# Indexer scores kept by VectorE instead of ScalarE in a decoder block with sparse attention

## The diff under test

ScalarE no longer copies the summed scores from PSUM to SBUF; VectorE does, in between its counting passes. The copies of block k+1 are dealt out over the rounds of step k (a round is up to two counting passes), ahead of the passes of their round; those of block 0 come before everything. The waits move along: for the sum of the chunk, and for the mask made from the buffer's last owner.

```diff
@@ pe_attn, use(x)
-                    at_least(e, a_sc, ch)
+                    at_least(e, v_sc, ch)
@@ act_attn, after(x)
-                if x[0] == "I" and x[3] == 3:
-                    c = x[2]
-                    ch = CH0[t] + c
-                    W = width(t, c)
-                    e.wait_ge(e_sum, ch + 1)
-                    if t >= 3 and c == 0:
-                        e.wait_ge(v_msk, MG0[t - 2])
-                    e.activation(sc[t % 3][:, 512 * c:512 * c + W], bk[6][:, 0:W], AF.Copy).then_inc(a_sc, 1)
@@ dve_attn
+            def keep_scores(t, c):
+                W = width(t, c)
+                e.wait_ge(e_sum, CH0[t] + c + 1)
+                at_least(e, v_msk, MG0[t - 2] if t >= 3 else 0)
+                e.tensor_copy(sc[t % 3][:, 512 * c:512 * c + W], bk[6][:, 0:W]).then_inc(v_sc, 1)
@@ stats_of
-                    e.wait_ge(a_sc, CH0[t] + c + 1)
+                    e.wait_ge(v_sc, CH0[t] + c + 1)
@@ dve_attn, main loop
+            for c in range(NCH[0]):
+                keep_scores(0, c)
             for k in range(NS + 1):
                 if k < NS:
                     stats_of(k)
                 first = list(range(N1[k])) if k < NS else []
                 second = list(range(N1[k - 1], NP[k - 1])) if k else []
-                for q in range(max(len(first), len(second))):
+                rounds = max(len(first), len(second))
+                chunks = NCH[k + 1] if k + 1 < NS else 0
+                for q in range(rounds):
+                    for c in range(chunks * q // rounds, chunks * (q + 1) // rounds):
+                        keep_scores(k + 1, c)
                     if q < len(second):
                         count(k - 1, second[q])
                     if q < len(first):
                         count(k, first[q])
+                for c in range(0 if rounds == 0 else chunks, chunks):
+                    keep_scores(k + 1, c)
                 if k:
                     mask(k - 1)
```

More of the change, by code:

```diff
@@ L421, in build_nc @@
         p_q, p_qi = sem("q_ready"), sem("qi_weighted")
-        e_rf, a_ring, e_sum, a_sc, e_av = (sem("ring_filled"), sem("ring_read"), sem("scores_summed"),
+        e_rf, a_ring, e_sum, v_sc, e_av = (sem("ring_filled"), sem("ring_read"), sem("scores_summed"),
                                            sem("scores_kept"), sem("av_done"))
```

## What the kernel has to compute

```python
# x (4, 4096, 1024) float32; 8 heads of 64; 8 indexer heads of 64; Q_BLOCK 128
rel = jax.nn.relu(jnp.einsum('bqhd,bsd->bqhs', qib, ki))
scores = jnp.einsum('bqhs,bqh->bqs', rel, wib).astype(jnp.float32)
scores = jnp.where(causal[None], scores, -jnp.inf)
_, idx = lax.top_k(scores, topk)                    # topk = 256
...
logits = jnp.einsum('bqhd,bqkhd->bqhk', qb, k_sel).astype(jnp.float32) * scale
p = jax.nn.softmax(logits, axis=-1).astype(v.dtype)
return jnp.einsum('bqhk,bqkhd->bqhd', p, v_sel)
```

## Where the time went without the edit

| what | value |
|---|---|
| time, median of 3 runs | 1831.97 us (1831.77 to 1836.83) |
| the profiled execution's own time | 1831.09 us |
| its span on the slowest core, core 7 | 1829.8 us |
| spans of the 8 cores | 1815.4 to 1829.8 us |
| VectorE (DVE) busy | 1068.1 us, 58% |
| ScalarE (ACT) busy | 1059.1 us, 58% |
| TensorE (PE) busy | 1412.4 us, 77% |
| GpSimd (POOL) busy | 595.0 us, 33% |

### One profiled run, no edit

One profiled execution on the slowest core, in us unless ns is written; L12 is line 12 of the kernel. 1 busy time (PEld: TensorE's weight loads), 2 busy tenths in 40 slices (PEclk: granted clock), 3 DMA queues, 4 the chain that ended last, 5 costly groups with the idle time before them and its releaser, 6 DMA issues.

```text
span 1829.8 us, 40970 instructions; the slowest of 8 cores (1815.4 to 1829.8 us)
## 1 busy us (share of the span) xinstructions
PE 1412.4 (77%) x16216; PEld 822.4 (45%) x16216; DVE 1068.1 (58%) x1306; ACT 1059.1 (58%) x1544; POOL 595.0 (33%) x1423
## 2 busy tenths in 40 slices
PE   2458898999599866777777888898537764699984
PEld 1247787888455412233333444444224443355431
DVE  4254444433365458998999998887315545442344
ACT  3226455555477578999998999998413221133322
POOL 2423333321256534321222122235551000433154
PEclk9779999999799957889888999999768876799997
DMA  8943452222334100000000000000199992679465
GB/s 132 152 102 91 93 131 84 65 66 72 108 119 118 60 27 18 10 10 7 4 10 10 2 10 10 10 10 8 30 188 242 239 242 85 138 94 109 93 202 189
DMA packets 127561, 155.21 MB, mean 85 GB/s; under 512 B 46288, under 2 KB 89552, under 8 KB 127376
## 3 DMA queue, kind: packets, MB, share of 16 engines
q0 software_dynamic: 54080, 69.21, 22.3%
q1 hardware_dynamic: 73296, 83.38, 15.3%
HBM read 146.51 MB, written 35.91 MB: 100 GB/s over the span
## 4 chain that ended last, share of the span: by engine, by line
PE 46%; DVE 15%; ACT 11%; issue 9%; POOL 7%; DMA 6%; POOLq 1%; SPq 0%; ACTq 0%; DVEq 0%
DVE s_junk L1352 8%; PE bank L1851 7%; PE bank L1086 6%; PE bank L1205 5%; PE bank L783 5%; ACT s_Eb L1280 5%; PE bank L1569 4%; PE bank L747 4%; PE bank L1209 3%; DMA s_x1g<-x_d,s_idx 3%; ACT s_Ab L1276 2%; PE bank L811 2%; DMA s_sgab<-sga_d 2%; PE bank L711 2%; PE bank L470 1%
## 5 line engine op out<-in xcount | busy, mean ns | idle before, releaser
L1352 DVE TENSOR_SCALAR_CACHE_REDUCE s_junk<-s_sc,s_point 128x1280 uint8<-128x1280 f32 (+11 forms) x198 | 500.4, 2577 | 57.1 <-POOL s_point L1427 47.1
L1280 ACT ACTIVATE s_Eb<-bank 128x1024 bf16<-128x1024 f32 x272 | 278.3, 1029 | 54.7 <-PE bank L1209 37.5
L1276 ACT ACTIVATE s_Ab<-bank 128x1024 bf16<-128x1024 f32 (+1 forms) x288 | 276.8, 994 | 7.4 <-PE bank L1197 6.9
L1205 PE MATMUL bank<-s_Mb,s_ident 128*128 128x512 bf16 x544 | 180.4, 416 | 47.0 <-ACT s_Eb L1280 30.1
L1425 POOL TENSOR_SCALAR s_flag<-s_cnt,s_Q2tab 128x1 f32<-128x1 f32 x198 | 63.3, 320 | 327.3 <-DVE s_junk L1352 325.8
L1197 PE MATMUL bank<-s_kiT,s_qiTb 64*128 64x512 bf16 (+1 forms) x576 | 123.3, 427 | 57.5 <-ACT s_Ab L1276 35.9
L1569 PE MATMUL bank<-s_wo,s_mT 128*128 128x512 bf16 x256 | 87.4, 517 | 51.9 <-DVE s_mT L1648 51.9
L1209 PEld LDWEIGHTS bank<-s_qTb,s_KT 64*128 64x128 bf16 x2176 | 65.7, 98 | 132.3 <-issue 132.3
L1086 PE MATMUL bank<-s_wA,s_hTA 128*128 128x512 bf16 (+1 forms) x768 | 125.1, 320 | 0.0
L783 PE MATMUL bank<-s_hTB,s_wB 128*128 128x128 bf16 x2048 | 121.0, 220 | 1.1 <-issue 1.1
L1236 PE MATMUL bank<-s_V,s_Eb 128*128 128x66 bf16 x2176 | 119.2, 198 | 1.9 <-ACT s_Osb L1295 1.4
(11 more groups left out here) (267 smaller groups left out, 2632.2 us busy)
## 6 DMA issues: line engine op xcount, KB each, us to landing
s_xt<-x_full SPq DMA_DIRECT2D x42, 512.0 KB, 3.7
s_gsh<-s_gT SPq DMA_DIRECT2D x256, 39.0 KB, 2.0
s_xob<-x_full SPq DMA_DIRECT2D x16, 512.0 KB, 10.0
x_d<-s_x1r SPq DMA_DIRECT2D x16, 512.0 KB, 11.3
s_W<-w_down POOLq DMA_DIRECT2D x16, 512.0 KB, 39.2
s_wB<-w_own POOLq DMA_DIRECT2D x2, 2048.0 KB, 45.9
sga_d<-s_sga_s SPq DMA_DIRECT2D x16, 256.0 KB, 2.4
mc_d<-s_mc_s SPq DMA_DIRECT2D x16, 256.0 KB, 2.3
```

What stands on the lines that cost most here:

```text
L1205: e.matmul(d[:, h, :].rearrange("p (a b) -> p a b", a=4), ident[:], Mb[:, kb, :].unsqueeze(1).to_broadcast([128, 4, 128]), start=True, sto ...
L1276: e.activation(Ab[n % 6][:, :, 0:W], pair(r)[:, :, 0:W], AF.Relu).then_inc(a_ring, 1)
L1280: e.activation(Eb[n % 3][:], pair(r), AF.Exp, scale=ATT_SCALE).then_inc(a_ring, 1)
L1352: e.tensor_scalar(junk[p][:, 0:L], sc[t % 3][:, 0:L], pt[p][:], 0.0, ALU.is_ge, ALU.add, accum_out=cnt[p][:]).then_inc(v_cnt[p], 1)
```

## On the chip

New time over old: 1.0346, so slower.

The changed kernel took 1894.72 us (median of four; 1893.09 to 1895.26 in three of them, 1994.31 in the fourth) against 1832.34 us: a ratio of 1.0346, 95% interval 1.0325 to 1.0367, so 62 us or 3.5% slower. The profiled execution took 1893.1 us, its span on the slowest core, core 3, is 1891.8 us.

A forecast was written before the change was run, and what follows sets the result against it. Attention has two nearly full chains, with VectorE becoming the limit where blocks are large: 28 us of copies plus 10 of waits, less 24 of used-up waiting, give 14 us more; shrinking blocks net nothing. Forecast 1846 us, range 1832 to 1866.

The forecast's parts named there:

- The price of a copy: VectorE in the attention stage: 692 ns per copy reading PSUM, 675 ns reading SBUF; about 48 us for 72 copies.
- VectorE's work in a step of large blocks: Attention steps of large blocks: eight copies raise VectorE's work from 58.2 to 63.7 us, making it the limit, about 2 us later.
- the count of the waits: End of large-block steps: VectorE waits for TensorE's last sums, another 1 to 2 us a step, 10 us in all.
- The waiting ahead of the statistics: VectorE in the attention stage: of 38.7 us spent waiting ahead of its statistics, about 24 us are used up.
- ScalarE's 12 us of copies: Steps where blocks shrink: ScalarE gets back 21 copies, 12 us; the later last count and mask return the 12 us.
- the strongest way to the other side: Attention stage: copies fall into VectorE's 38.7 us of waits, ScalarE's 42 us return without new stalls, about 1818 us; faster 0.13.

## Looking back

### Why the direction was right and the size four times too small

The forecast was 14 us slower (1846 us, range 1832 to 1866); it came out 62 us slower, 1894.7 us.

The main cause is a ring of waits, shown by experiment. VectorE works in order. Its copy of a chunk of scores (512 keys) waits for TensorE's sum. The first sum of the next step (a step is one query block) waits for the signs, a small tile that GpSimd makes only after the start of its threshold search. That search waits for VectorE's statistics, which stand behind VectorE's mask and last count, and these stand behind the last copy. With ScalarE doing the copies as before and VectorE keeping only the places and waits, the kernel took 1896.3 us, all of the loss. With the signs made ahead of the start of the search and the last copy moved behind the mask, and all copies still on VectorE, it took 1833.5 us (ratio to the kernel before 1.0027, interval 0.9988 to 1.0066).

That second figure flatters the change a little, as the kernel before gains from the signs too: with them made first it took 1814.5 us (ratio 0.9929, interval 0.9904 to 0.9953). Against that kernel the copies on VectorE, with both moves, still cost 17 us of the attention stage (629.7 against 612.3 us). There VectorE was busy 40 us more and idle 23 us less, so this rest goes with its added work. By this comparison some 45 of the 62 us came from the place of the copies in VectorE's order, and some 17 from their work, beyond what VectorE's idle time took up.

Point by point:

- The price of a copy was right: 692 ns was taken from the nearest read of PSUM, and the copy of 512 columns took 687 ns in the groups by form; 72 copies took 47.4 us against 48 forecast. The Trainium skill (VectorE: DVE Perf Modes, the section on the TRN2 errata) gives 120 cycles and one per column at 0.96 GHz for a copy out of PSUM, an estimate of 658 ns; the measurement is 4% above it.
- The forecast said that eight copies make VectorE's work in a step of large blocks 63.7 us and VectorE the limit, about 2 us later a step. The work was right: VectorE was busy 63.3 us in such a step, against 58.3 before. That it set the length of the step was not: the step lasted 70.0 us, with 6.7 us of waits. Only with both moves did the step last about as long as VectorE's work, 63.6 us. In the changed kernel itself the added work hid in part behind the waits: with every copy done twice, 47 us more of work, it took about 20 us longer (two runs).
- The step that failed is the count of the waits. The forecast had "another 1 to 2 us" a step for the last copy, some 10 us in all, and nothing for the start of a step. It looked at the end of the ring only. At the start of a large step TensorE's first sum waited 8.39 us for the signs (0.81 us in the kernel before). Over the stage TensorE's idle time ahead of its sums grew from 19.7 to 78.7 us, and ahead of turning the mask from 8.2 to 40.9 us. In four steps of large blocks VectorE then waited 4.50 us ahead of its first copy, 18.0 us in all, time in which it had counted before. The step from one aggregation of the statistics to the next grew from 61.8 to 70.0 us and from 63.8 to 73.0 us where blocks are largest (core 3 in both kernels).
- The waiting ahead of the statistics was indeed used up, all 38.7 us of it where the forecast used 24, but 75.4 us of waiting ahead of the copies took its place.
- Where blocks shrink, the forecast let ScalarE's 12 us of copies come back and later masks cost as much again, nothing net. That also failed. From the tenth aggregation to the last, the kernel before took 278.4 us (994.2 to 1272.6) and the changed one 307.9 us (1032.5 to 1340.4), 29 us more. TensorE comes late to its last sum, since it started late, and VectorE waits for that sum instead of counting. On core 3, in the same stretch of both kernels, VectorE's work grew by 12 us (245.7 to 258.0), and its idle time, which the copies were to fill, by 17 (32.4 to 49.9).

The last point, in VectorE's timeline of the changed kernel, in the step that counts blocks of 3584 and 3072 keys; the mask comes only after this wait, one more count behind it:

```profile
1154.95 0.09 DVE L1350 DVE_READ_ACCUMULATOR s_junk<-s_sc,s_point 128x1 f32 x1
1161.81 0.69 DVE L1331 COPY s_sc<-bank 128x512 f32<-128x512 f32 x1 [6.77 <-PE bank L1227]
1162.41 3.40 DVE L1350 TENSOR_SCALAR_CACHE_REDUCE s_junk<-s_sc,s_point 128x3072 uint8<-128x3072 f32 x1
1165.74 0.75 DVE L1358 TENSOR_SCALAR s_msk<-s_sc,s_point 128x1024 bf16<-128x1024 f32 x1
```

The forecast also named the strongest way to the other side: 1818 us, if the copies fell into VectorE's idle time and ScalarE's 42 us came back. It did not happen. The last copy waits for the same sum that the idle time ahead of the statistics had waited for, so it could not fill that time.

The two moves overlap. On average over the eight cores the signs first took 47.8 us off the stage, the last copy behind the mask 18.4 us, and both together 58.4 us instead of 66.2. What is left open: how the added work splits between the steps of the changed kernel, where it partly hides behind waits (the copies done twice were run too seldom for an interval); and whether a second PSUM bank for the sums would help, which was not tried.

The Trainium skill (PSUM — Partial Sum Buffer, section on engine and sequencer instructions) states that the queues of ScalarE, VectorE and GpSimd are strictly first in, first out. By that rule VectorE's ready count cannot pass its waiting copy; the trace agrees, with the count at 964.95 us (3840 keys, its threshold long made) starting only behind the copy that had waited 4.50 us, where the kernel before started it 0.3 us after the aggregation.

### What to carry to other kernels

When an operation moves to another engine, list what it will wait for and what stands behind it in that engine's order, then follow each of those to its end; if the list comes back to the operation, each round of the loop can pay its whole latency, and busy times alone do not show it. Here the sign in the profile was a full engine that became less busy after it was given more work (VectorE, 96 to 89 of 100 us). The ring opened by moving, on an engine in it, an operation that does not need the ring's result (GpSimd's signs) ahead of one that does: that move alone took 48 of the 63 us off the stage. Then try the same move in the kernel before, to see what of the gain belongs to the change; here 13 us of it did not.

### What the runs showed of the hardware

TensorE's granted clock was lower where TensorE waited more: from 880 to 980 us it was 0.95 of full speed at 80 us busy before, and 0.81 at 65 us busy after, averages between the levels of 1.2 and 2.4 GHz. The eight matmuls of a sum took 1.04 us right after the wait of 8.39 us and 0.61 us at the end of the step before it. They took 1.04 us in the kernel before too, after idle times of only 1.10, 0.39, 0.40 and 0.81 us within 5 us, and TensorE's busy time over the stage was about the same, 503.4 us before and 498.6 us after. On ScalarE the copy of 512 columns out of PSUM took 0.61 us on average, on VectorE 0.69 us.
